# A decoder step on one core: the stores of result tiles 0 and 1 cut into 119 and 9 rows

## What was changed

SyncE stores each of the tiles 0 and 1 of `y_prompt` by two transfers, of rows 0 to 118 and of rows 119 to 127, one right after the other, where one transfer stored all 128 rows. A row is 8 KB in both cases, and the wait ahead of the stores is the same. `out` is the helper that issues a transfer and counts it.

```diff
@@ -318,7 +318,8 @@
         sp.dma_start(gf[0:1, :], row.rearrange("(a n) -> a n", a=1)).then_inc(S["gf_in"], 16)
         for t in range(2):
             sp.wait_ge(S["y_done"], t + 1)
-            out(yp[P * t:P * t + P], h1[t][:])
+            for p, n in ((0, 119), (119, 9)):
+                out(yp[P * t + p:P * t + p + n], h1[t][p:p + n, :])
         for d in range(4):
             part = slice(512 * d, 512 * d + 512)
             sp.wait_ge(S["y_done"], 3 + d)
```

## What the kernel has to compute

```python
def peer_block(x, wq, k1, k2, U, V):
    ...
    g = jax.nn.softmax(sc, axis=-1)
    act = jax.nn.gelu(jnp.einsum('nd,nhjd->nhj', x.astype(F32), U[e].astype(F32)), approximate=False)
    out = jnp.einsum('nhj,nhjd->nd', g * act, V[e].astype(F32))
    return out.astype(x.dtype)
...
        hp = hp + peer(rmsnorm(hp, norm2_g[l]), peer_wq[l], peer_k1[l], peer_k2[l], peer_u[l], peer_v[l])
...
    y_prompt = rmsnorm(hp, final_norm_g)
    y_sample = rmsnorm(hs, final_norm_g)
```

## Baseline

| | |
|---|---|
| time, median of 3 runs | 2405.72 us (2402.93 to 2406.05) |
| the profiled execution's own time | 2413.42 us |
| its span in the profile | 2411.0 us |
| TensorE busy | 2018.9 us (84%) |
| VectorE busy | 1420.9 us (59%) |
| ScalarE busy | 669.8 us (28%) |
| GpSimd busy | 388.8 us (16%) |
| moved by transfers in all | 841.77 MB, mean 349 GB/s |
| of it by the 320 gathers | 671.11 MB, 65.5% of 16 engines' span |
| chain that ended last | DMA 48%, PE 35%, DVE 9%, issue 4% |
| gather, median from issue to landing | 21.8 us |
| stores of `y_prompt` | 2 transfers of 1024.0 KB |

### One profiled run, no edit

How to read it: one execution, slowest core, us unless ns; L and a number is a source line. 1 busy time by engine, 2 the same in 40 slices (tenths; PEclk the granted TensorE clock), 3 DMA queues, 4 the chain that set the end, 5 groups by cost and what they waited for, 6 DMA issues and landing times.

```text
span 2411.0 us, 20926 instructions
## 1 busy us (share of the span) xinstructions
PE 2018.9 (84%) x7406; PEld 1130.4 (47%) x7406; DVE 1420.9 (59%) x2257; ACT 669.8 (28%) x1560; POOL 388.8 (16%) x368
## 2 busy tenths in 40 slices
PE   6999999998897889878799878777777777877776
PEld 6998999985673333333343433222332222222221
DVE  4434444555675676785455687777777444544444
ACT  4333333233562221231111333222222111211112
POOL 0000000010002122231111332211111111121210
PEclk9999999988898999999999989999999999999999
DMA  6544534436978999999999999999999999999996
GB/s 194 178 131 160 162 125 141 140 109 203 404 309 361 426 420 424 427 425 425 426 425 426 424 427 428 428 428 428 428 427 429 427 429 427 428 429 427 429 427 255
DMA packets 154803, 841.77 MB, mean 349 GB/s; under 512 B 11303, under 2 KB 97123, under 8 KB 108155
## 3 DMA queue, kind: packets, MB, share of 16 engines
q0 software_dynamic: 46080, 671.11, 65.5%
q1 hardware_dynamic: 108620, 169.33, 20.1%
HBM read 830.19 MB, written 10.21 MB: 349 GB/s over the span
## 4 chain that ended last, share of the span: by engine, by line
DMA 48%; PE 35%; DVE 9%; issue 4%; ACT 2%; SPq 1%; POOL 0%; ACTq 0%; DVEq 0%; POOLq 0%
DMA rows_in<-in_peer_uv,expert 47%; PE bank L353 8%; PE bank L1298 6%; PE bank L1299 6%; PE bank L1300 6%; DVE rows_in L764 4%; DVE h L772 2%; PE bank L441 1%; PE bank L1276 1%; PE bank L400 1%; PE bank L401 1%; PE bank L402 1%; ACT diag L550 1%; PE bank L1486 1%; SPq L1212 1%
## 5 line engine op out<-in xcount | busy, mean ns | idle before, releaser
L353 PE MATMUL bank<-rows_in,diag 128*128 128x512 f32 (+1 forms) x2312 | 1091.3, 618 | 323.5 <-ACT diag L550 323.3
L764 DVE CUSTOM_DVE_ANT_0 rows_in<-rows_in,x2n 128x2048 f32<-128x2048 f32 x320 | 733.4, 2292 | 605.1 <-DMA rows_in<-in_peer_uv,expert 604.5
L353 PEld LDWEIGHTS bank<-rows_in,diag 128*128 128x128 f32 (+1 forms) x2312 | 405.6, 183 | 994.9 <-ACT diag L550 501.3
L677 POOL DMA_INDIRECT rows_in<-in_peer_uv,expert x320 | 361.4, 1129 | 1419.0 <-PE bank L353 1109.9
L537 ACT ACTIVATE dots<-dots 128x1 f32<-128x1 f32 x320 | 64.9, 203 | 1210.9 <-DVE dots L764 1210.9
L1298 PE MATMUL bank<-xnh,wh 128*128 128x336 f32 (+2 forms) x912 | 290.4, 318 | 3.9 <-DVE wl L1821 3.9
L1299 PE MATMUL bank<-xnl,wh 128*128 128x336 f32 (+2 forms) x912 | 286.2, 314 | 0.0
L1300 PE MATMUL bank<-xnh,wl 128*128 128x336 f32 (+2 forms) x912 | 286.1, 314 | 0.0
L1821 DVE TENSOR_TENSOR wl<-wring,wh 128x2048 fp32r<-128x2048 f32 (+1 forms) x57 | 130.2, 2285 | 235.6 <-ACT wh L1587 235.6
L1587 ACT CAST wh<-wring 128x2048 fp32r<-128x2048 f32 (+1 forms) x57 | 108.1, 1898 | 302.6 <-PE bank L1300 229.5
L1298 PEld LDWEIGHTS bank<-xnh,wh 128*128 128x128 f32 (+1 forms) x912 | 171.7, 188 | 12.3 <-issue 10.4
(11 more groups left out here) (316 smaller groups left out, 1398.2 us busy)
## 6 DMA issues: line engine op xcount, KB each, us to landing
wring<-in_w_in SPq DMA_DIRECT2D x28, 2048.0 KB, 8.1
wf<-in_peer_wq SPq DMA_DIRECT2D x16, 1024.0 KB, 7.8
wk<-in_peer_wq SPq DMA_DIRECT2D x32, 512.0 KB, 10.2
wf<-in_w_out SPq DMA_DIRECT2D x14, 1024.0 KB, 10.4
wk<-in_w_out SPq DMA_DIRECT2D x28, 512.0 KB, 10.4
kT<-in_keys_t SPq DMA_DIRECT2D x16, 512.0 KB, 7.8
vpage<-in_cache_v SPq DMA_DIRECT2D x16, 512.0 KB, 7.4
rows_in<-in_peer_uv,expert POOLq DMA_INDIRECT x320, 21.8
```

What stands on the lines that cost most here:

```text
L353: mm = pe.matmul(accs[t][d][0:w, :], diag[(sums_by(r) - 1) % ND][:, 0:w], rows_in[SLOT[r]][:, D + 512 * d:D + 512 * d + 512], start=(r == ...
L677: nc.gpsimd.indirect_dma_start(out=rows_in[SLOT[r]][:], out_offset=None, in_=UV_DR, in_offset=bass.IndirectOffsetOnAxis(ap=ids[:, j:j + 1] ...
L764: nc.vector.tensor_tensor_reduce(u, u, x2n[t][:], 1.0, 0.0, ALU.mult, ALU.add, dots[t % 2][:, j:j + 1]).then_inc(S["dot_done"], 1)
```

## A guess before measuring

The prediction took the kernel as bound by its gathers from about 860 us on, the slowest DMA engine setting the end; 2405.7 - 4.9 (two stores of 2.45 us) = 2400.8 us, range 2397.5 to 2406.0.

## Measured

The edit hardly moved the run time (+0.41%).

The change made the kernel slower: 2415.9 us (median of 6 runs, 2412.91 to 2417.41) beside 2404.19 us before (6 runs, 2400.78 to 2406.05), a ratio of 1.0041 with a 95% interval of 1.0030 to 1.0052 (the ratio on record is not the quotient of the two medians, which would be 1.0049). A second comparison with more runs (the last experiment) gave 1.0027 (1.0015 to 1.0038).

A forecast was written before the change was run, and what follows sets the result against it.

The forecast's parts named there:

- the stores cost gather time: Around the first store, engines never idle: each 1.05 MB store displaces 2.45 us of gathering at 428 GB/s, two 4.9 us.
- equal numbers of rows go to as many engines as divide the count: At the stores: 128 rows are 8 on each of 16 engines; 119 are 17 on each of seven, 9 on nine.
- one engine is slowest and the others lead it by up to 11 us: At the end of the gathers: most engines are through near 2384 us, two work until about 2391, one until 2395.
- the slow engine lies outside the seven: At both stores: slow engines outside the seven carrying the 119 rows bring the end 4.9 us earlier, to 2400.8 us.
- The only ground that the prediction named for that choice: On the DMA engines: the skill calls 7 and 15 usually slower and puts such a transfer on the lowest-numbered engines.
- The rival that the prediction named: At both stores: the slowest engine is one of the seven, gets 6.1 us more, 2411.8 us; slower was given 0.13.
- the extra issue on SyncE costs nothing: On SyncE at the stores: an extra issue costs nothing, as SyncE waits for nothing else.

The follow-up runs named there:

- the last experiment: The change itself run once more, unaltered, against more runs of the kernel before: 2414.41 us (9 runs) beside 2406.68 us (14 runs), ratio 1.0027.

## Afterwards

### Why the prediction was wrong

The prediction was 2400.8 us, 4.9 us less than before; the change took 2415.9 us, more than before. The main cause of the outcome: 119 rows are stored by seven DMA engines, each of which carries 17 or 18 rows in place of 8, and an engine that is slowest with the gathers is one of the seven. Each store gives that engine up to 10 more rows of 8 KB, at 0.306 us a row by its share of 428 GB/s, which is 3.06 us; the gathers, and with them the kernel, wait for it. Measured, the last 187 of the 320 gather rounds, which hold both stores, take 934.0 us in place of 927.7, in both traces of the change: 6.3 us or 0.26%, beside time ratios of 1.0041 (1.0030 to 1.0052) and 1.0027 (1.0015 to 1.0038). The part of the first ratio above 0.26% stays open.

- **That the stores cost gather time, 2.45 us each at 428 GB/s: right.** With both stores moved behind the last gather, the rounds took 922.7 us, 5.0 us less for the two; the same 5 us then stood at the end, and the time did not change (1.0001).
- **That equal numbers of rows go to as many engines as divide the count: right.** A store of 128 rows shows 16 packets beyond its rows when whole, 16 when cut into 119 and 9, 8 with 125 and 3 rows and 2 with 127 rows and 1 row, one for each engine of each transfer by that rule (16; 7 + 9; 5 + 3; 1 + 1). While the stores ran, the rate of the 119-row store was 6.6 times, and of a 125-row store 5.2 times, that of a 127-row store. The Trainium skill's "DMA: Bandwidth & Descriptors" (section "Why a DMA increments its semaphore by 16 and not by 1") gives this rule, the largest count up to 16 that divides the rows; these counts and rates agree with it.
- **That one engine is slowest and the others lead it by up to 11 us: borne out as far as it was tested.** Before and after the change the total falls to 24 GB/s, about one engine's share, at the end of the gathers. A 127-row store on one engine had cost 33.2 us when it had ended, where 120 extra rows make 36.7, and the 104 rounds from there to just ahead of the second store took 508.3 us in place of 513.2. That fits an engine that was a few us ahead and is 1% faster than the slowest; how far each of the others leads in mid-stream was not measured.
- **That the slow engine lies outside the seven, so that it would lose all its rows and the end come 4.9 us earlier: wrong, and this is the step that failed.** The prediction said that no row told which engine it was, and still took this as the likeliest case. With 119 and 9 rows the loss was 6.3 us, all that 10 extra rows a store cost: a lead of the loaded engines would have made it smaller. With 125 and 3 rows, on five engines, it was 10.7 us, where 17 or 18 extra rows a store make 10.4 to 11.0. And between the stores the rounds kept their pace (104 of them 513.9 us with 119 and 9 rows, 513.8 before), as they would if the same engine went on setting it. So an engine without a lead is among the seven, and among the five as well; the lead of the others did not matter.
- **The only ground that the prediction named for that choice.** The Trainium skill's "DMA: Bandwidth & Descriptors" (section "Latency and other measured facts") calls engines 7 and 15 usually the slower ones, and its section "Why a DMA increments its semaphore by 16 and not by 1" puts an uneven transfer on the lowest-numbered engines. These runs give no engine a number. But if the second statement holds here, an engine that carries rows of a five-way transfer is one of 0 to 4, and then the first does not hold for this kernel's slowest engine.
- **The rival that the prediction named, that the slowest engine is one of the seven and gets 6.1 us more: right in cause and size** (6.3 us measured). A slower kernel had been given a chance of only 0.13.
- **That the extra issue on SyncE costs nothing: right.** Two transfers of 112 and 16 rows, which divide evenly, took 927.7 us for the same rounds and 0.9994 (0.9982 to 1.0006) of the time before.

### What to carry to other kernels

While a kernel is bound by its transfers, what a store costs is set here by the number of its rows that fall to one DMA engine, less what lead that engine has over the slowest, and the rates over all engines together don't show that. It is safest to keep the row count of a transfer beside such a stream divisible by 16, as 128, 112 and 16 are: a cut into two transfers is harmless if both parts are even in this sense (112 and 16), and costs 0.3 us for each extra row of 8 KB on the slowest engine if not (6.3 us for two stores in 119 and 9 rows, 10.7 us in 125 and 3). That some engines have slack is no use until it is known which ones a transfer is dealt to, so an unknown engine should be treated as the slow one.

### What the runs showed of the hardware that was not expected

A store on one engine holds up a stream of gathers over all 16: with 127 rows on one engine the whole core fell to 22 GB/s for stretches of a few microseconds, although the other 15 engines had none of the 127 rows. On that engine 69 store packets ran in 60 us, so 128 rows take about 110 us there, while the whole kernel lost only 33 and 40 us to the two stores, and regained 5 us between them. And the part of the kernel ahead of the first store scatters by 8 us between executions (1437.7 to 1445.6 us for the same gather in seven traces), while the 187 rounds behind it repeat to 0.1 us (934.01 and 934.03 us for the change, 927.72 and 927.66 us for two even variants): a difference of 0.26% that single spans hide is plain between two events of one trace.
